# Extra products on TensorE in the last three tiles of an expert layer

**Trace summary.** The page is one execution under the profiler, slowest core; times in us unless marked ns, Lnnn a source line. Parts: engine busy times, 40 slices in busy tenths (PEclk is TensorE's granted clock), DMA queues, the critical chain, the costliest instruction groups (busy, mean ns, idle before and its releaser), DMA issues.

```text
span 615.9 us, 6133 instructions; the slowest of 8 cores (613.2 to 615.9 us)
## 1 busy us (share of the span) xinstructions
PE 445.0 (72%) x2464; PEld 199.8 (32%) x2464; DVE 222.1 (36%) x400; ACT 129.8 (21%) x223; POOL 85.7 (14%) x127
## 2 busy tenths in 40 slices
PE   2848998699899899874658455654777666666665
PEld 1515664256455456541112002222231212121211
DVE  4503312262233847364000002230953434343435
ACT  5303212332233645441000003001210101010101
POOL 2400022101010102121000003020121111111120
PEclk9977999799999998899557766565575565665567
DMA  8997999999999999999999999999999999999996
GB/s 250 333 342 279 309 335 342 346 342 341 313 341 346 343 343 322 334 345 341 347 349 320 336 347 346 345 350 326 342 343 339 344 343 342 349 346 341 346 336 213
DMA packets 25056, 204.71 MB, mean 332 GB/s; under 512 B 3102, under 2 KB 3520, under 8 KB 4420
## 3 DMA queue, kind: packets, MB, share of 16 engines
q0 software_dynamic: 12528, 121.64, 58.1%
q1 hardware_dynamic: 12500, 82.68, 39.4%
HBM read 204.05 MB, written 0.26 MB: 332 GB/s over the span
## 4 chain that ended last, share of the span: by engine, by line
DMA 60%; PE 26%; DVE 5%; issue 4%; SPq 2%; ACT 2%; POOL 0%; DVEq 0%; ACTq 0%; POOLq 0%
DMA w_slot<-in_weights 41%; DMA uv_slot<-in_experts,expert 19%; PE kv L1081 8%; PE kv L1086 4%; PE kv L1387 3%; PE mid L1400 2%; PE side L1065 2%; PE kv L1065 2%; ACT w_hi L494 2%; PE mid L1101 1%; DVE w_lo L711 1%; PE turn L1065 1%; DVE junk L1032 1%; SPq L331 1%; SPq L340 1%
## 5 line engine op out<-in xcount | busy, mean ns | idle before, releaser
L711 DVE TENSOR_TENSOR w_lo<-w_slot,w_hi 128x1024 fp32r<-128x1024 f32 x64 | 77.3, 1235 | 122.5 <-ACT w_hi L494 122.4
L1032 DVE CUSTOM_DVE_ANT_0 junk<-uv_slot,kv 128x1024 f32<-128x1024 f32 x64 | 75.6, 1218 | 116.6 <-DMA uv_slot<-in_experts,expert 90.2
L494 ACT ACTIVATE w_hi<-w_slot 128x1024 fp32r<-128x1024 f32 x64 | 65.8, 1053 | 122.8 <-DMA w_slot<-in_weights 114.1
L1081 PE MATMUL kv<-w_hi,tok_hi 128*128 128x512 f32 (+1 forms) x192 | 67.0, 432 | 29.6 <-ACT w_hi L494 17.9
L382 POOL DMA_DIRECT2D w_slot<-in_weights x52 | 27.9, 537 | 281.8 <-PE mid L1101 78.3
L1081 PE MATMUL kv<-w_hi,tok_lo 128*128 128x512 f32 (+1 forms) x192 | 63.9, 416 | 0.0
L1400 PE MATMUL mid<-uv_slot,z 128*32 128x512 f32 x256 | 59.2, 1000 | 1.6 <-DMA uv_slot<-in_experts,last_rows 1.2
L1086 PE MATMUL kv<-w_lo,tok_hi 128*128 128x512 f32 (+1 forms) x192 | 58.4, 414 | 2.5 <-DVE w_lo L711 2.4
L1387 PE MATMUL kv<-xp,sel_high 96*128 96x512 f32 x64 | 36.0, 680 | 30.6 <-DVE dot L1032 30.6
L1081 PEld LDWEIGHTS kv<-w_hi,tok_hi 128*128 128x128 f32 (+1 forms) x192 | 34.8, 193 | 59.5 <-issue 50.2
L1387 PE MATMUL kv<-xp,sel_low 96*128 96x512 f32 x64 | 34.7, 660 | 23.7 <-DVE dot L1032 23.7
(11 more groups left out here) (232 smaller groups left out, 290.7 us busy)
## 6 DMA issues: line engine op xcount, KB each, us to landing
w_slot<-in_weights SPq DMA_DIRECT2D x76, 1024.0 KB, 20.2
w_slot<-in_weights POOLq DMA_DIRECT2D x52, 1024.0 KB, 17.3
hid<-in_hid SPq DMA_DIRECT2D x4, 544.0 KB, 10.4
uv_slot<-in_experts,expert POOLq DMA_INDIRECT x30, 24.6
out_h<-out_sb SPq DMA_DIRECT2D x1, 256.0 KB, 2.0
rpb<-in_rpb SPq DMA_DIRECT2D x1, 224.0 KB
subk<-in_subk SPq DMA_DIRECT2D x1, 128.0 KB
ident<-in_ident SPq DMA_DIRECT2D x1, 64.0 KB, 12.3
```

The lines of the kernel that those rows point to most:

```text
L494: act.activation(w_hi[i % SPLITS][:], w_slot[n % RING][:, first:first + 1024], ACT.Copy).then_inc(ev["hi_ready"], 1)
L711: dve.tensor_tensor(w_lo[i % SPLITS][:], w_slot[n % RING][:, first:first + 1024], w_hi[i % SPLITS][:].bitcast(F32), ALU.subtract).then_inc ...
L1032: dve.tensor_tensor_reduce(junk[:, half], uv_of(i)[:, half], kv[:, half], 1.0, 0.0, ALU.mult, ALU.add, dot[:, i, b:b + 1]).then_inc(ev["do ...
L1081: pe.matmul(kv[0:size, base + 512 * h:base + 512 * (h + 1)], tok[:, k, first:first + size], hi[:, 512 * h:512 * (h + 1)], start=k == 0 and ...
```

**Timings so far.**

| quantity | value |
|---|---|
| time, median of 3 runs | 618.17 us (617.71 to 619.32) |
| profiled execution, time | 617.66 us |
| profiled execution, span of the slowest core (core 5) | 615.9 us |
| spans of the eight cores | 613.2 to 615.9 us |
| mean granted TensorE clock of the cores | 0.710 to 0.773 |
| TensorE products busy, core 5 | 445.0 us (72%) |
| VectorE busy, core 5 | 222.1 us (36%) |
| HBM read | 204.05 MB, 332 GB/s over the span |
| chain of waits: DMA, TensorE | 60%, 26% |

**Task.**

```python
def chunk(xc):
    ...
    g = jax.nn.softmax(sc, axis=-1)
    u = expert_u[e]
    v = expert_v[e]
    a = jax.nn.gelu(jnp.einsum('cd,chkd->chk', xc, u).astype(jnp.float32))
    return jnp.einsum('chk,chkd->cd', (g * a).astype(xc.dtype), v)
```

**Patch.** In each of the iterations 29, 30 and 31, TensorE makes eight products after the sum. All eight have the same operands, constant marks (`sel_low`, 96 rows; 128 columns as weights, 512 as the moving side), and write the bank `side`, which nobody reads any more. A wait ahead of the loop is for the last reader of that bank.

```diff
             pe.wait_ge(ev["q2_ready"], WAVES)
+            moving = sel_low[:].rearrange("p u g b k -> p (u g b k)")
+
+            def keep_busy(count):
+
+                for _ in range(count):
+                    pe.matmul(side[:], moving[:, 0:P], moving[:, 0:GC], start=True, stop=True)
+
+            pe.wait_ge(ev["rstd2_ready"], 1)
             spread(0)
             for i in range(1, WAVES * PAIRS):
                 spread(i)
                 expert_sum(i - 1)
+                if i >= WAVES * PAIRS - 3:
+                    keep_busy(8)
                 if i == 2:
```

**Estimate beforehand.** At the last tiles, cores wait in turn for DMA's expert rows and the chain product, dot, mark, sum. The third batch's +0.7 us, taken as +1.0 because the slowest core decides, gave 619.2 us, range 617.6 to 622.8.

**Outcome.** About level: a run takes 0.37% more time than it did.

Over 21 executions each, the changed kernel took 620.54 us (619.83 to 623.17) and the kernel before 618.57 us (616.72 to 621.79). The ratio is 1.0037, 95% interval [1.0028, 1.0046]: slower by 2.0 us between the medians and by 2.3 us by the ratio, where +1.0 us was forecast. The time is inside the forecast range, but outside the outcome called likeliest, a change within 0.3%.

The account below looks back on a forecast made before the run.

Parts of the forecast that it names:

- the outcome called likeliest: Whole kernel time: a change within 0.3% was given chance 0.60, against 0.06 for faster and 0.34 for slower.
- Where the batches stand: Last tiles: no transfer moves, as the last gathers wait only for sums that end before the first extra product.
- The price of a batch on TensorE: Eight added products with weight loads: about 4.2 us at half clock and, estimated by halving, 2.1 us at full.
- The clock rises earlier: TensorE, busy without a gap from the first batch at 599.90, gets full clock near 601 us instead of 607.
- First and second batch, 0.6 and 0.1 us late and won back: Last two spreads: first batch 0.6 us late, recovered by a faster spread; second leaves half a spread about 0.1 us late.
- The third batch, +0.7 us: Between the sum DMA releases at 609.18 and the last sum: last sum ends at 613.4 against 612.65, +0.7 us.
- cores that were at half clock win back about as much: Last two sums, 4.35 us at half clock: the raised clock regains about the third batch's +0.7 us on such cores.
- The slowest core: End of kernel: the slowest of eight cores decides, so +1.0 us was taken in place of the third batch's +0.7.

**Why the forecast held within its range and missed the size.**

**The main cause.** The third batch, eight products between the sum of tile 30 and the last sum, lies on the path to the end. At full clock it costs more than the raised clock gives back, and the clock is not safe there. From the start of tile 30's sum to the end of the output add, the one core at full clock took 4.20 us before and the six at half clock 5.08 to 5.14 us; in the changed kernel seven cores, all at full clock, took 5.54 to 5.58 us, and the slowest, at half clock for most of it, 7.12 us. The variants of the change gave, as means over the eight cores of one execution each, in us (they ran on three chips, and the kernel before was traced on the first alone; each ratio is to the kernel before on the same chip):

| kernel | tile 29's dots to tile 30's sum | tile 30's sum to the end | ratio of the times |
|---|---|---|---|
| before | 9.23 | 4.93 | 1 |
| changed | 9.26 | 5.75 | 1.0037 [1.0028, 1.0046] |
| changed, run again | 9.27 | 6.18 | 1.0052 [1.0029, 1.0075] |
| third batch left out | 9.23 | 4.86 | 1.0018 [1.0000, 1.0035] |
| only the third batch | 9.42 | 7.78 | 1.0047 [1.0030, 1.0064] |
| third batch three times as large | 9.33 | 10.39 | 1.0094 [1.0079, 1.0110] |
| third batch ahead of tile 30's sum | 9.94 | 3.87 | 1.0001 [0.9984, 1.0018] |
| first batch left out | 9.63 | 5.65 | 1.0032 [1.0013, 1.0050] |

The loss is in the second stretch wherever the third batch stands in it, and gone where it does not. With the third batch alone the mean span of the cores was 2.95 us above before; with it left out, 0.54 us. With it ahead of the sum, in the wait for DMA, the sum began 0.7 us later and the rest was 1.1 us shorter, so that all 24 products cost nothing that can be measured.

The forecast was +1.0 us and the loss 2.0 to 2.3 us. That the time still fell inside the range is owed to its width, up to 4.6 us above before, and not to the sum.

**Where the batches stand: right.** The forecast said that no transfer moves and that only the third batch stands directly on the path. Tile 29 began at 597.88 us before and 598.20 us after on the mean, and DMA read the same 204.05 MB from HBM. The sum of tile 30 started as long behind tile 29's dots as before (9.23 and 9.26 us).

**The price of a batch on TensorE: right at full clock, 0.4 us too high at half.** Forecast 2.1 us, estimated by halving a row at half clock, and 4.2 us at half. Measured 2.11 us and 3.78 us, 264 and 472 ns a product. The Trainium skill, page "TensorE: Matmul & The Clock Gate", section "Wait — 56ns, not 53.3ns?", gives 426.7 ns from start to start of 512-column products at 1.2 GHz and 215.7 ns at 2.4 GHz (for trn2). The batches stand above both by 48 and 46 ns a product; why was not isolated.

**The clock rises earlier: right in kind.** Forecast near 601 us instead of 607. On the slowest core the granted clock was 0.80 in 598 to 599 us and 1.00 after; on core 4 it was 0.50 until 605 us. The first batch took 2.50 to 3.78 us for that reason.

**First and second batch, 0.6 and 0.1 us late and won back: partly wrong.** From tile 29's dots to tile 30's the mean grew from 3.10 to 3.77 us, and from there to tile 31's from 3.75 to 3.94 us: 0.86 us in all, which the faster spreads did not win back. When the changed kernel was run again it was 0.56 us (3.50 and 3.91). But the delay fell into the wait for v rows ahead of tile 30's sum, and with the first two batches alone the end of the output add came as early as before (14.09 us behind tile 29's dots, against 14.16).

**The third batch, +0.7 us, and "cores that were at half clock win back about as much": this is the step that failed.** The sum of +0.7 us ended at TensorE's last product. There it holds: from the start of tile 30's sum to the last product 3.47 us before (core 5) and 4.10 us after (core 1), +0.63 us, since most of the batch fits into the waits for the weights `z` and the last v rows. But it left out the output add. Before, its first half ran beside the last sum, and the add ended 0.73 us behind the last product; after the batch all v rows are there, the last sum runs in one go, both halves come behind it, and the add ends 1.45 us behind. So the batch costs 1.35 us at full clock (5.55 against 4.20 us), about twice the term. A core that was at half clock needed 5.08 to 5.14 us before. The raised clock gives it 0.9 us, which would have paid for 0.7 but not for 1.35, so it loses about 0.45 us.

The forecast also let the clock stay at full. TensorE idles about 2 us ahead of these sums, waiting for v rows, and on some cores the clock falls in or behind that gap. On the slowest core, after 2.65 us idle, sum and batch took 1.62 and 3.13 us instead of 1.06 and 2.11. In a second execution such a core took 1.94, 3.78 and 1.94 us. With the third batch left out, the clock also fell there: on one core, after 1.96 us idle, it was at half for the whole last sum, which took 3.06 us.

The Trainium skill, page "TensorE: Matmul & The Clock Gate", section "Why this matters for your kernels", advises against long idle gaps between bursts of matmuls, since the clock then goes back to half. The trace agrees in kind: with the batch placed in the gap ahead of the last sums, both ran at a granted clock of 1.00 on all eight cores. The gaps of about 2 us behind which the clock fell here are shorter than those that the page warns of; the measurement decides.

**The slowest core: undersized in the first pair.** The forecast added 0.3 us for it. In the profiled pair the mean span of the cores rose by 1.2 us (614.5 to 615.7) and the slowest by 2.2 us (615.9 to 618.1): a clock that falls on one core is enough. When the changed kernel was run again, 12 times beside 23 of the kernel before, the slowest core rose by 2.99 us and the mean by 1.90 us, but the spread between executions is too wide to be sure of that difference. In the profiled pair the slowest core before had begun its last tiles late (tile 29 at 600.58 us) and finished them in 12.80 us; after, it had begun at 598.49 us and needed 16.90 us.

**What stays open.** The stretches of the last three tiles grew by 0.85 and 1.29 us in two profiled executions, the mean span over 12 executions by 1.90 us. Whether the difference is chance between executions or a small cost ahead of tile 29 was not settled; no experiment put the same products far from the end. Whether the first batch helps or harms is open too: with it left out the mean span was 1.05 us above before instead of 1.90. What makes the clock fall on one core and not on another with nearly the same gap was not isolated either.

**What to carry to other kernels.**

Products that only raise the clock must run where the engine waits for something else anyway; placed between the last release and the last product, eight of them took 2.1 to 3.8 us and put the end off by 1.35 us even at full clock. Follow the path to the last instruction of all, not only to the last product: here half of that price appeared in the output add behind it. Look for the last idle gap ahead of the final work, since a clock raised before that gap may be lost in it. On several cores count the slowest one: here the clock held on seven of eight, and the eighth set the time.

**What the runs showed of the hardware.**

- The granted clock fell behind idle times of TensorE of about 2 us and not always: 1.96 us idle was followed by a fall about 1 us after work had resumed on one core (third batch left out, core 0), while 2.13 us idle on another was not followed by one through 4 us of work (changed kernel, core 1).
- A fall can come after dense work has resumed. With 24 products in a row, 5.75 us on one core (0.24 us each) stood beside 7.35 us on another; both had idled for about 2.1 us before the sum ahead of the batch (2.12 and 2.09 us). On the second the granted clock was 1.00 in 616 to 617 us, when work resumed, 0.74 in 617 to 618, and 0.50 until 620.
